# Attention over key tiles taken from both ends, with keys loaded in outer and inner halves

## The edit

The tiles of a head are taken in the order 0, 1, 31, 30, 2, 3, 29, 28, ... 14, 15, 17, 16: each group of four has two wide and two narrow tiles, 1088 columns in all in every group (512 + 496 + 16 + 32 in the first, 288 + 272 + 240 + 256 in the last). Counters now go by position i, and the tile is `order[i]`. GpSimd adds the tiles at position 1 of each group (kb 1, 3, ... 15) in place of kb 3, 7, ... 31; VectorE adds the other 24, the first of them as a copy in place of a sum of two slots. The first pass of the next head starts with the products on the outer key quarters (10 of the 20) and is spread evenly over 28 tiles. Keys are loaded as an outer part (quarters 0 and 3) and an inner part (quarters 1 and 2), each with one DMA for each destination; for head 0 the keys of the first pass come in two loads in place of four.

```diff
--- before.py
+++ after.py
@@ -1222,16 +1222,22 @@
     QT = OWN // P
     KQ = P // STEP
 
-    POOL_TILES = [kb for kb in range(2, NT) if kb % 4 == 3]
     PS, LAGP, RUN = 8, 2, 4
+    order = [kb for g in range(NT // RUN) for kb in (2 * g, 2 * g + 1, NT - 1 - 2 * g, NT - 2 - 2 * g)]
+    POOL_AT = [i for i in range(NT) if i % RUN == 1]
+    NPOOL, NDVE = len(POOL_AT), NT - len(POOL_AT)
+    INNER_AT = NT // 2
+    OUTER, INNER = 0, 1
     NSB = 3
     PRE_BANKS, FREE_BANKS = (3, 4), (3, 4, 6, 7)
     HQ, QD = OWN // 2, T // 4
-    pre = [(r, ch) for r in range(QT) for ch in range(2 * (r + 1))]
+    NCH = 2 * QT
+    outer_first = [(r, ch) for r in range(QT) for ch in range(2 * (r + 1)) if ch < 2 or ch >= NCH - 2]
+    pre = outer_first + [(r, ch) for r in range(QT) for ch in range(2, min(2 * (r + 1), NCH - 2))]
+    pre_last = [max(n for n, x in enumerate(pre) if x[0] == r) for r in range(QT)]
     NPR = len(pre)
     PRE_IN = 28
-    weight = np.cumsum([0] + [kb + 2 for kb in range(PRE_IN)]).tolist()
-    pre_cut = [NPR * weight[min(i, PRE_IN)] // weight[PRE_IN] for i in range(NT + 1)]
+    pre_cut = [NPR * min(i, PRE_IN) // PRE_IN for i in range(NT + 1)]
     k_v = c.khi_t.rearrange("(h d) t -> h d t", d=HD), c.klo_t.rearrange("(h d) t -> h d t", d=HD)
     v_v = o["v_all"].rearrange("(t p) (h d) -> h p t d", p=P, d=HD)
     q_v = c.q_t.rearrange("(h d) t -> d h t", d=HD)
@@ -1259,7 +1265,7 @@
         rec, on, og = sb("rec", [P, HQ]), sb("on", [P, HQ]), mx.fox_og
         q_in, v_in, g_in = [sem("q_in0"), sem("q_in1")], [sem("v_in0"), sem("v_in1")], [sem("g_in0"), sem("g_in1")]
         c_in = [sem("c_in0"), sem("c_in1")]
-        k_in, one_in = ([[sem(f"{n}_in{j}_{qd}") for qd in range(4)] for j in range(2)] for n in ("k", "k_one"))
+        k_in, one_in = ([[sem(f"{n}_{part}_in{j}") for part in ("outer", "inner")] for j in range(2)] for n in ("k", "k_one"))
         ones_set, z_set, q_ready, q_high, q_low, rows_set = (sem(n) for n in ("ones_set", "z_set", "q_ready", "q_high", "q_low", "rows_set"))
         pre_s, pre_max, nm_done, nm_tr, m_done = (sem(n) for n in ("pre_s", "pre_max", "nm_done", "nm_tr", "m_done"))
         sc, ex, pv, added, added_pool = sem("scores"), sem("exp_done"), sem("pv_done"), sem("added"), sem("added_pool")
@@ -1270,12 +1276,13 @@
         def q_from(kb):
             return KQ * kb
 
-        def pool_sums(h, kb):
-
-            return len(POOL_TILES) * h + sum(t <= kb for t in POOL_TILES)
-
-        def sums_of(h, kb):
-            return (NT - 1) * h + kb - pool_sums(h, kb)
+        def pool_sums(h, i):
+
+            return NPOOL * h + sum(t <= i for t in POOL_AT)
+
+        def sums_of(h, i):
+
+            return NDVE * h + i + 1 - sum(t <= i for t in POOL_AT)
 
         @block.sync
         def _(sp):
@@ -1320,42 +1327,47 @@
         @block.gpsimd
         def _(pool):
 
-            def load_keys(h, qd, quarters, first=True, scored=True):
-
-                j, ts = h % 2, slice(QD * qd, QD * (qd + quarters))
+            def quarters(x, part):
+
+                t = x.rearrange("p (qd t) -> p qd t", t=QD)
+                return t[:, 0:4:3] if part == OUTER else t[:, 1:3]
+
+            def load_keys(h, part, first=True, scored=True):
+
+                j = h % 2
                 if h >= 2:
-                    pool.wait_ge(sc, NT * (h - 2) + NT // 4 * (qd + quarters))
+                    pool.wait_ge(sc, NT * (h - 2) + (INNER_AT if part == OUTER else NT))
                 if first:
-                    pool.dma_start(kone[0:HD, j, ts], k_v[0][h, :, ts]).then_inc(one_in[j][qd], 16)
+                    pool.dma_start(quarters(kone[0:HD, j], part), quarters(k_v[0][h], part)).then_inc(one_in[j][part], 16)
                 if scored:
-                    pool.dma_start(kst[0:HD, j, ts], k_v[0][h, :, ts]).then_inc(k_in[j][qd], 16)
-                    pool.dma_start(kst[HD:P, j, ts], k_v[1][h, :, ts]).then_inc(k_in[j][qd], 16)
+                    pool.dma_start(quarters(kst[0:HD, j], part), quarters(k_v[0][h], part)).then_inc(k_in[j][part], 16)
+                    pool.dma_start(quarters(kst[HD:P, j], part), quarters(k_v[1][h], part)).then_inc(k_in[j][part], 16)
 
             def add_head(h):
-                for kb in POOL_TILES:
-                    n, q0 = NT * h + kb, q_from(kb)
+                for i in POOL_AT:
+                    n, q0 = NT * h + i, q_from(order[i])
                     pool.wait_ge(ex, n + 1)
-                    if kb == POOL_TILES[0]:
+                    if i == POOL_AT[0]:
                         if h >= 2:
                             pool.wait_ge(folded, h - 1)
                         pool.tensor_copy(acc_pool[:, h % 2, q0:], p[:, n % PS, q0:]).then_inc(added_pool, 1)
                     else:
                         pool.tensor_tensor(acc_pool[:, h % 2, q0:], acc_pool[:, h % 2, q0:], p[:, n % PS, q0:], A_).then_inc(added_pool, 1)
-                    pool.wait_ge(added_pool, pool_sums(h, kb))
-                    if 1 <= h <= NPG // 2 and kb % (NT // 2) == NT // 2 - 5:
-                        past.gather(pool, a, 2 * (h - 1) + kb // (NT // 2))
-                    if h + 2 < NF and kb == NT // 2 + 3:
-                        load_keys(h + 2, 0, 2)
+                    pool.wait_ge(added_pool, pool_sums(h, i))
+                    if 1 <= h <= NPG // 2 and i in (9, 25):
+                        past.gather(pool, a, 2 * (h - 1) + i // INNER_AT)
+                    if h + 2 < NF and i == INNER_AT + 1:
+                        load_keys(h + 2, OUTER)
                 if h + 2 < NF:
-                    load_keys(h + 2, 2, 2)
-
-            for qd in range(4):
-                load_keys(0, qd, 1, scored=False)
+                    load_keys(h + 2, INNER)
+
+            for part in (OUTER, INNER):
+                load_keys(0, part, scored=False)
             for h in range(2):
-                for qd in (0, 2):
-                    load_keys(h, qd, 2, first=h > 0)
+                for part in (OUTER, INNER):
+                    load_keys(h, part, first=h > 0)
                 if h == 0:
-                    pool.memset(acc_pool[:, :, 0:q_from(POOL_TILES[0])], 0.0).then_inc(ones_set, 1)
+                    pool.memset(acc_pool[:, :, 0:q_from(order[POOL_AT[0]])], 0.0).then_inc(ones_set, 1)
                     pool.wait_ge(ones_set, 1)
                     for r in range(2):
                         pool.tensor_copy(halves[HD * r:HD * (r + 1), :], c.ident[HD * r:HD * (r + 1), HD * r:HD * (r + 1)]).then_inc(ones_set, 1)
@@ -1389,28 +1401,25 @@
                     r, ch = pre[n]
                     dve.wait_ge(pre_s, NPR * h + n + 1)
                     dve.tensor_reduce(pm[:, h % 2, r, ch:ch + 1], c.bank[banks[n % len(banks)]][:], AX.X, ALU.max).then_inc(pre_max, 1)
-                    if n + 1 == NPR or pre[n + 1][0] != r:
+                    if n == pre_last[r]:
                         dve.wait_ge(pre_max, NPR * h + n + 1)
-                        dve.tensor_reduce(nm[:, h % 2, r:r + 1], pm[:, h % 2, r, 0:ch + 1], AX.X, ALU.max, negate=True).then_inc(nm_done, 1)
+                        dve.tensor_reduce(nm[:, h % 2, r:r + 1], pm[:, h % 2, r, 0:2 * (r + 1)], AX.X, ALU.max, negate=True).then_inc(nm_done, 1)
 
             def max_row(h):
                 dve.wait_ge(nm_tr, h + 1)
                 dve.tensor_copy(qlo[HD:HD + 1, h], c.bank[5][HD:HD + 1, :]).then_inc(m_done, 1)
 
-            def add(h, kb):
-                n = NT * h + kb
-                if kb == 0 or kb in POOL_TILES:
+            def add(h, i):
+                if i in POOL_AT:
                     return
+                n, q0 = NT * h + i, q_from(order[i])
                 dve.wait_ge(ex, n + 1)
-                q0 = q_from(kb)
-                if kb == 1:
+                if i == 0:
                     if h >= 2:
                         dve.wait_ge(folded, h - 1)
-                    elif h == 0:
-                        dve.wait_ge(z_set, 1)
-                    dve.tensor_tensor(acc[:, h % 2], p[:, (n - 1) % PS], p[:, n % PS], A_).then_inc(added, 1)
+                    dve.tensor_copy(acc[:, h % 2], p[:, n % PS]).then_inc(added, 1)
                 else:
-                    dve.wait_ge(added, sums_of(h, kb - 1))
+                    dve.wait_ge(added, sums_of(h, i - 1))
                     dve.tensor_tensor(acc[:, h % 2, q0:], acc[:, h % 2, q0:], p[:, n % PS, q0:], A_).then_inc(added, 1)
 
             def finish(h):
@@ -1432,19 +1441,19 @@
             max_row(0)
             low_q()
             for h in range(NF):
-                for kb in range(NT):
+                for i in range(NT):
                     if h + 1 < NF:
-                        maxima(h + 1, pre_cut[kb], pre_cut[kb + 1], PRE_BANKS)
-                        if kb == PRE_IN + 1:
+                        maxima(h + 1, pre_cut[i], pre_cut[i + 1], PRE_BANKS)
+                        if i == PRE_IN + 1:
                             max_row(h + 1)
-                    if kb >= LAGP:
 ```

(71 more changed lines are left out.)

## What the kernel has to compute

```python
def fox_attend(q, c_q, q_pos, k, v, c_k):
    s = jnp.einsum('bqhd,bkhd->bhqk', q, k).astype(jnp.float32) * (HEAD_DIM ** -0.5)
    s = s + jnp.swapaxes(c_q, 1, 2)[..., :, None] - jnp.swapaxes(c_k, 1, 2)[..., None, :]
    causal = jnp.arange(k.shape[1])[None, :] <= q_pos[:, None]
    s = jnp.where(causal, s, -jnp.inf)
    p = jax.nn.softmax(s, axis=-1)
    return jnp.einsum('bhqk,bkhd->bqhd', p.astype(v.dtype), v)
```

## Baseline

| | us |
|---|---|
| measured, median of 3 runs | 1119.46 |
| measured, lowest and highest | 1107.37 and 1126.72 |
| profiled execution, span of the slowest core (core 0) | 1093.7 |
| profiled execution, spans of all cores | 1068.3 to 1093.7 |
| TensorE busy in that span | 943.0 (86%) |
| VectorE, ScalarE, GpSimd busy | 596.2, 315.8, 148.5 |
| first and last exponential of the attention, core 0 | 720.5 and 932.6 |

### Its profile

One profiled execution on the slowest core, in us unless ns is written; L12 is line 12 of the kernel. 1 busy time (PEld: TensorE's weight loads), 2 busy tenths in 40 slices (PEclk: granted clock), 3 DMA queues, 4 the chain that ended last, 5 costly groups with the idle time before them and its releaser, 6 DMA issues. The chain is left out here.

```text
span 1093.7 us, 14585 instructions; the slowest of 8 cores (1068.3 to 1093.7 us)
## 1 busy us (share of the span) xinstructions
PE 943.0 (86%) x5542; PEld 715.9 (65%) x5542; DVE 596.2 (55%) x1004; ACT 315.8 (29%) x611; POOL 148.5 (14%) x265
## 2 busy tenths in 40 slices
PE   6098979999999999999988993569999999774897
PEld 4086868879888787878756773236656666432684
DVE  5135835547273655647458652537757774369413
ACT  6114123131141413131242210164344434305101
POOL 2031700000000000000000002012324431006000
PEclk9599978888899999999999996569879987886699
DMA  6333414425144443625432618975656840490111
GB/s 193 80 88 102 105 50 105 91 89 117 50 137 69 116 101 101 125 90 135 148 111 78 123 49 71 225 151 112 140 122 139 174 91 5 134 284 2 39 58 58
DMA packets 127680, 116.42 MB, mean 106 GB/s; under 512 B 82950, under 2 KB 98800, under 8 KB 125426
## 3 DMA queue, kind: packets, MB, share of 16 engines
q1 hardware_dynamic: 122218, 93.43, 35.0%
q0 software_dynamic: 4352, 22.05, 9.7%
q10 hardware_dynamic: 1040, 0.00, 0.1%
HBM read 82.43 MB, written 33.02 MB: 106 GB/s over the span
## 5 line engine op out<-in xcount | busy, mean ns | idle before, releaser
L1178 PE MATMUL banks<-x_hi,w_hi 128*128 128x512 f32 x488 | 200.5, 411 | 16.9 <-DVE u_stage L930 6.6
L1178 PE MATMUL banks<-x_lo,w_hi 128*128 128x512 f32 x488 | 198.0, 406 | 0.0
L1178 PE MATMUL banks<-x_hi,w_lo 128*128 128x512 f32 x488 | 197.9, 405 | 0.0
L1178 PE MATMUL banks<-w_hi,x_hi 128*128 128x390 f32 x256 | 100.7, 393 | 50.2 <-ACT v_stage L1062 24.8
L1178 PEld LDWEIGHTS banks<-x_hi,w_hi 128*128 128x128 f32 x488 | 96.1, 197 | 43.3 <-issue 16.8
L1474 ACT ACTIVATE probs<-banks,negc 128x512 f32<-128x512 f32 (+7 forms) x192 | 86.6, 480 | 124.0 <-PE banks L1525 113.3
L1178 PEld LDWEIGHTS banks<-x_hi,w_lo 128*128 128x128 f32 x488 | 96.0, 197 | 21.9
L1178 PEld LDWEIGHTS banks<-x_lo,w_hi 128*128 128x128 f32 x488 | 96.2, 197 | 20.1
L1391 DVE TENSOR_REDUCE part_max<-banks 128x1 f32<-128x512 f32 x120 | 79.5, 685 | 32.3 <-PE banks L1500 24.1
L1523 PE MATMUL banks<-qhi,k_hi_lo 128*128 128x512 f32 (+7 forms) x192 | 79.4, 414 | 18.9 <-ACT qlo L1459 18.1
L1178 PEld LDWEIGHTS banks<-w_hi,x_hi 128*128 128x128 f32 x256 | 52.8, 206 | 62.3 <-ACT v_stage L1062 25.6
(11 more groups left out here) (381 smaller groups left out, 1475.7 us busy)
## 6 DMA issues: line engine op xcount, KB each, us to landing
x_raw<-in_x_t SPq DMA_DIRECT2D x72, 256.0 KB, 4.6
w_lo_raw<-in_w_in SPq DMA_DIRECT2D x5, 1536.0 KB, 9.2
out_v_all<-v_stage SPq DMA_DIRECT2D x32, 192.0 KB, 3.9
u_ft<-u_stage SPq DMA_DIRECT2D x24, 256.0 KB, 2.0
khi_t<-k_split SPq DMA_DIRECT2D x24, 256.0 KB, 2.3
klo_t<-k_split SPq DMA_DIRECT2D x24, 256.0 KB, 2.6
u_chunks<-u_ft SPq DMA_DIRECT2D x64, 96.0 KB
k_hi_lo<-khi_t POOLq DMA_DIRECT2D x12, 512.0 KB, 7.3
```

The source lines that it names most:

```text
L1178: mm = pe.matmul(dst, lhsT, rhs, start=(k == 0 and ws is whi and xs is xhi), stop=(k == KD - 1 and ws is wlo))
```

## On the chip

Slower: a run takes 3.5% more time than it did.

The changed kernel took 1142.22 us (median of four executions, 1139.78 to 1147.80). The kernel before took 1115.63 us on the same chip. The ratio is 1.0346 with a 95% interval of 1.0256 to 1.0436: slower by 3.5%, where 1096 us and a gain of 2% were forecast. Some executions of any of these kernels fall into a slower state of the chip; ratios and intervals leave those out, which is why 1.0346 is not the quotient of the two medians, and of the two experiments whose profile fell in it no stage times are used, but for four cores in one place that says so.

What follows compares the result with a forecast made beforehand. TensorE was taken to bound the attention, through its clock and small waits. Fewer clock drops (18 to 25 us) and the even spread (1.5 us) led to 1119.5 - 23 = 1096 us, with a range of 1078 to 1119 us.

Steps and rivals of the forecast that it cites:

- What bounds the attention: Attention: TensorE sets the pace, busy 9.34 to 10 us of each 10; only its clock and small waits can move the time.
- The drops at the ends of heads go: Narrow tiles at head ends: groups of equal columns end most clock drops, giving 18 to 25 us on the slowest core.
- the 18 us counted for the two drops of core 0: Core 0's attention: two clock drops at head ends, each costing 3.7 + 5.0, about 9 us.
- the upper end, 25 us: Core 3 keeps its clock at every head boundary; its span is 25.4 us shorter than core 0's, part perhaps arising elsewhere.
- The even spread gives 1.5 us: First pass of the next head: even spread cuts TensorE's waits for VectorE's maxima, perhaps 0.3 us in each of five heads.
- The rival, mixed groups too thin to bring the clock back: After cold start or a wait: one or two heads at 0.50, some 10 us more each, near 1140 us; slower-by-over-2% chance 0.06.
- The loads are well ahead of use: New key loads: same bytes, well ahead of use; head 0 waits for its query casts rather than its keys.

## Afterwards

### Why the prediction was wrong

**What bounds the attention: right.** TensorE was forecast to set the pace, with its clock and its small waits as the only things that the change can move. It has the same 5542 matmuls after the change, and what was lost in the attention is waits and half clock.

**The drops at the ends of heads go: right, but hidden.** The forecast was that groups of equal width (each has 1056 columns, 512 + 496 + 16 + 32 in the first, and not 1088) end the clock drops at the narrow end of a head and give 18 to 25 us on the slowest core. With the new tile order and the old weighted spread of the first pass, the clock was at 1.00 from the first copy to the end of the attention on core 4, heads 1 to 5 took 160.5 us (median of the cores) where the kernel before took 174.0, and that kernel took 0.9931 of the time before (0.9871 to 0.9991). The new order is the main difference left between these two kernels; key loads and sums differ too. So the mechanism is real and gives 13.5 us in these heads. It is smaller than the sum had it. A head in the new order takes 34.4 us at full clock (779.94 to 814.29 on core 4) and not 33.5, so the 18 us counted for the two drops of core 0 lose 0.9 us in each of five heads: 13.5. Head 0 gives 5.4 back. And the upper end, 25 us, was the whole difference between the slowest core and the one without drops, of which 15.1 us lie in heads 1 to 5 (174.1 and 159.0). Two of the head starts that this was read from are those of the last narrow tile of the head before; they are 0.3 us early, which makes a drop 9.2 us in place of 8.7 and changes nothing.

**The even spread gives 1.5 us: this step failed.** The prediction counted the even spread of the first pass as a small gain, since it would thin the places where TensorE waits for VectorE's maxima. It looked only at the end of the head. At the other end the spread put products where there had been almost none, and made two waits. Behind VectorE's 2.6 us finish of the head before, the third product waits 2.00 us for a maximum, in four heads of six. And the first product, at position 1, asks for the next head's decay row, which is loaded only at that time: 3.92 to 7.45 us in head 0, and again behind it on three cores (0.8 to 1.4 us). **The even spread is the main cause of the measured outcome**: with it undone, and nothing else, the ratio falls from 1.0346 to 0.9931, and the attention from the first exponential on is 39.7 us shorter (12.9 in head 0, 26.8 behind it), 3.6% of the time. Put alone into the kernel before, it lengthened heads 1 to 5 from 174.0 to 186.2 us.

**Why short waits cost so much.** Four waits of 2.00 us are 8 us. Heads 1 to 5 took 187.3 us with the even spread and 160.5 with the old one, 26.8 more. The other 19 us came with the granted clock, which fell from 2.4 to 1.2 GHz right behind a wait (1.00, 0.78, 0.50 in three windows of 4 us on core 2) and stayed there for 20 us or more of work at half speed after 13 of the 32 waits of 2.00 us. In heads 1 to 5 the clock was at its lower level for 60 us with the even spread (median of the cores), and for none with the old one. With the first pass starting later, two cores of one execution had the same four waits of 2.23 us each, 10.8 and 10.9 us of idle time ahead of these products in all, and took 173.1 us at a mean clock of 0.95 and 203.4 at 0.79. The Trainium skill, TensorE: Matmul & The Clock Gate, section "A second HAM failure mode: psum-queue depth-cycling", tells of a kernel whose PE "micro-idles between MM groups frequently enough that HAM oscillates" (HAM is the page's name for the unit that gates this clock); the traces here agree, with drops behind single waits of 2.00 us, and behind two of 0.45 and 0.72 us close together. Removing the two kinds of wait in part went the same way: with VectorE's finish split in four the ratio was 1.0195 (1.0014 to 1.0376), with the first pass spread over positions 4 to 27 it was 1.0184 (1.0094 to 1.0274), with both 1.0112 (1.0000 to 1.0224), where TensorE still waited 0.72 and 1.22 us. Only with both does the interval part from the changed kernel's (1.0256 to 1.0436). That the rest of the way to 0.9931 is those last waits was not tried.

**The rival, mixed groups too thin to bring the clock back: right in part.** It was forecast to end near 1140 us. The time did, at 1142.22, but mostly for another reason, so that the number fits is luck. After the first score the clock stayed low for 31 to 61 us with the even spread (53 at the median of the cores) and for 11 to 64 us with the old spread in the new order, against 12 to 14 us before. Head 0 took 58.8, 45.9 and 40.5 us. So 12.9 of the 18.3 us lost in head 0 go with the spread, and 5.4 remain with the order, the halves and the sums together. Which of the three it is was not isolated; with head 0 in the old order and the spread even the clock came back 18 to 26 us after the first score, which points to the order. Part of it may be the decay row again: with the old spread seven cores still waited 0.93 to 3.52 us for their first product in head 0, where one core of the kernel before waited 1.19.

**The loads are well ahead of use: missed.** The forecast was that the key loads, which move the same bytes, land well ahead of use. It held for the keys. The decay row, which the change doesn't touch, was late, since the change moved the product that needs it from position 5 to position 1. The prediction also gave the new key loads nothing, since head 0 waits for its query casts and not for its keys. But the casts wait for the load of the queries, which is issued beside the key loads, and that came earlier: ScalarE's cast began 27.6 us after the first key load (core 0, changed) and not 30.3 (core 2, before). From that load to the first exponential the kernel before took 44.7 us (median of the cores), and with the even spread alone 44.6; the six kernels with keys in halves took 40.2 to 40.4. That is 4.3 us gained and not forecast, and it is part of the 0.9931.

### What to carry to other kernels

When work is spread more evenly over a loop, go through what every other engine does at each position where work arrives, and not only where it leaves: a lump on a helper engine (here 2.6 us of VectorE) or a load timed for a later use becomes a wait. A wait of the engine that sets the pace is to be priced with the clock that it may cost, and as a range: here 8 us of waits came with 19 us of slower work at the median of the cores. And a change that does two things should be timed in halves, since here one half gained 13.5 us in heads 1 to 5 and the other lost 26.8.

### What the runs showed of the hardware

VectorE's narrow adds became slower in the new order. One form of the running sum on one core (count | busy us, mean ns), first in the kernel before, then in the changed one with a GpSimd form beside it:

```profile
L1414 DVE TENSOR_TENSOR prob_sums<-prob_sums,probs 128x64 f32<-128x64 f32 x6 | 1.4, 225 | 1.1 <-ACT probs L1474 0.9
```

```profile
L1423 DVE TENSOR_TENSOR prob_sums<-prob_sums,probs 128x64 f32<-128x64 f32 x6 | 4.9, 824 | 0.1
L1355 POOL TENSOR_TENSOR prob_sums_pool<-prob_sums_pool,probs 128x432 f32<-128x432 f32 x6 | 7.0, 1165 | 25.8 <-ACT probs L1483 25.8
```

An add of 64 columns took 225 ns before and 824 ns after, while GpSimd now has the wide tiles and takes 1165 ns for one of 432 columns. This fits the Trainium skill, SBUF — State Buffer, section "SBUF: two separate sides": the port pair that VectorE and GpSimd share is an exclusive lock, "not a bandwidth split", when a VectorE instruction has two inputs in SBUF and the GpSimd one reads SBUF, as both of these adds do. The trace has both cases in one form: five of the six adds ran under a GpSimd add of 1.1 us and took 706 to 1005 ns, and the sixth met none and took 225. With the old weighted spread put back the same add took 225 ns again, as the two engines' adds met otherwise; but of all adds of up to 128 columns on core 0, 18 of 48 still met one (638 ns in the mean), against 25 of 48 with the even spread (699). It lengthens VectorE's lag where TensorE waits for it. The add of 64 columns that stood ahead of the finish took 1.00 us, and the wait that ended the queue was 2.00; with the even spread put alone into the kernel before no such add stands there, and the wait was 1.14 to 1.18. An estimate from these rows is that some 0.8 of the 2.00 us is this meeting, which the new order and GpSimd's new tiles brought; no run isolates it.

The same wait at the same position had very different prices from core to core: with the first pass spread evenly over positions 4 to 27, four waits of 2.23 us left heads 1 to 5 at 173.1 us on one core and at 203.4 us on another. Such waits are thus a source of spread between the cores as well, and the slowest core sets the time.
